# A third buffer of low parts for a ring slot, and head rows ahead of the convolution products

## What was changed

The raw part of the ring goes from 12 to 11 slots, so the ring has 14 slots, and the mixer slot gets stream chunk 13 instead of 14. `w_lo` gets a third buffer. Low part n may then be written once the chunk three split chunks earlier is used. The program order of VectorE moves with LOWS: three low parts instead of two stand in the convolution loop (after rows 5, 6 and 7), and each later one stands one split chunk earlier. In that loop the second attention step of each turn stands in front of `conv_products`.

```diff
-RAW_SLOTS = 12
+RAW_SLOTS = 11
 X_SLOT, MIXER_SLOT = RAW_SLOTS, RAW_SLOTS + 2
 SLOTS = RAW_SLOTS + 3
...
-LOWS = 2
+LOWS = 3
...
                 dve.wait_ge(glu_ready, i + 1)
                 if i == 0:
                     dve.wait_ge(conv_hist_set, 1)
+                attention(N_PAIRS + 2 * i + 1)
                 conv_products(i)
-                attention(N_PAIRS + 2 * i + 1)
                 conv_rows(i)
                 if 0 <= i - (CT - SPLITS) < LOWS:
                     low(SPLIT[i - (CT - SPLITS)])
```

## What the kernel has to compute

```
proj = x @ w_in + b_in                       # split into q | k | v | a, g
attn = sliding-window attention with sinks   # 16 heads, window 128
c    = silu(LN(causal_dwconv(a * sigmoid(g), conv_w) + conv_b))
x    = LN(ALPHA*x + concat(attn, c) @ w_out + b_out)
h    = dwconv3(x @ ffn_w_up)                 # split into hu, hg
x    = LN(ALPHA*x + (silu(hg) * hu) @ ffn_w_down)
```

## The kernel as it stood

| what | value |
|---|---|
| time, median of 3 | 572.96 us (571.02 to 573.37) |
| profiled execution: time, span of its slowest core | 568.41 us, 566.8 us |
| busy share: TensorE, VectorE, ScalarE | 97%, 81%, 66% |
| moved by the core | 184.87 MB, mean 326 GB/s |
| low part of a chunk (VectorE), high part (ScalarE) | 2251 ns, 1879 ns (means) |

### Profiler output for the unedited kernel

The page is one execution under the profiler, slowest core; times in us unless marked ns, Lnnn a source line. Parts: engine busy times, 40 slices in busy tenths (PEclk is TensorE's granted clock), DMA queues, the critical chain, the costliest instruction groups (busy, mean ns, idle before and its releaser), DMA issues.

```text
span 566.8 us, 9366 instructions; the slowest of 8 cores (565.5 to 566.8 us)
## 1 busy us (share of the span) xinstructions
PE 552.2 (97%) x2974; PEld 373.1 (66%) x2974; DVE 460.2 (81%) x578; ACT 375.9 (66%) x461; POOL 68.4 (12%) x92
## 2 busy tenths in 40 slices
PE   7899999999999999999999999999999999999997
PEld 6888889995567566666666666666666666655653
DVE  0044467899885888999999999999999999988896
ACT  0145640314985688887878887878887878777781
POOL 0300000000000314110111110111110111131110
PEclk9999999999999899999999999999999999999999
DMA  8999999999999999999999999999999999999983
GB/s 232 330 336 343 334 329 344 337 304 306 306 337 346 341 347 344 321 343 336 343 339 344 334 335 342 342 348 343 340 330 341 347 339 339 341 331 343 344 257 107
DMA packets 27853, 184.87 MB, mean 326 GB/s; under 512 B 3123, under 2 KB 3705, under 8 KB 6232
## 3 DMA queue, kind: packets, MB, share of 16 engines
q1 hardware_dynamic: 27374, 183.24, 96.3%
q10 hardware_dynamic: 432, 1.04, 0.5%
HBM read 182.65 MB, written 1.62 MB: 325 GB/s over the span
## 4 chain that ended last, share of the span: by engine, by line
PE 70%; DMA 8%; SPq 7%; DVE 6%; issue 5%; ACT 2%; DVEq 0%; ACTq 0%
PE psum L484 17%; PE psum L480 17%; PE psum L481 17%; PE psum L468 13%; DMA sb_ring<-w_down 6%; SPq L442 6%; DVE sb_w_lo L392 2%; DMA sb_ring<-w 2%; PE psum L535 1%; DVE sb_work L938 1%; PE psum L553 1%; PE psum L647 1%; PE psum L544 1%; PE psum L491 1%; PE psum L627 0%
## 5 line engine op out<-in xcount | busy, mean ns | idle before, releaser
L392 DVE TENSOR_TENSOR sb_w_lo<-sb_ring,sb_w_hi 128x2048 fp32r<-128x2048 f32 (+1 forms) x144 | 322.2, 2251 | 25.4 <-PE psum L484 14.7
L383 ACT ACTIVATE sb_w_hi<-sb_ring 128x2048 fp32r<-128x2048 f32 (+1 forms) x144 | 268.6, 1879 | 53.3 <-PE psum L484 40.3
L480 PE MATMUL psum<-sb_w_hi,sb_mix_hi 128*70 128x512 f32 (+1 forms) x404 | 158.3, 393 | 0.2 <-ACT sb_w_hi L383 0.2
L481 PE MATMUL psum<-sb_w_hi,sb_mix_lo 128*70 128x512 f32 (+1 forms) x404 | 156.8, 390 | 0.0
L484 PE MATMUL psum<-sb_w_lo,sb_mix_hi 128*70 128x512 f32 (+1 forms) x404 | 107.9, 390 | 1.8 <-DVE sb_w_lo L392 1.5
L468 PE MATMUL psum<-sb_ring 128*128 128x100 f32 (+2 forms) x832 | 102.0, 283 | 4.2 <-DMA sb_ring<-w_first 2.3
L468 PEld LDWEIGHTS psum<-sb_ring 128*128 128x128 f32 x832 | 98.8, 193 | 9.9 <-issue 9.8
L484 PEld LDWEIGHTS psum<-sb_w_lo,sb_mix_hi 128*70 128x70 f32 x404 | 55.4, 139 | 39.7 <-issue 5.6
L480 PEld LDWEIGHTS psum<-sb_w_hi,sb_mix_hi 128*70 128x70 f32 x404 | 56.7, 140 | 36.4 <-issue 1.3
L481 PEld LDWEIGHTS psum<-sb_w_hi,sb_mix_lo 128*70 128x70 f32 x404 | 56.6, 140 | 35.5 <-issue 0.8
L1122 POOL COPY sb_work<-sb_f_hist 128x8 f32<-128x8 f32 (+1 forms) x22 | 42.6, 1939 | 229.1 <-ACT sb_work L783 153.9
(11 more groups left out here) (123 smaller groups left out, 319.7 us busy)
## 6 DMA issues: line engine op xcount, KB each, us to landing
sb_ring<-w_up SPq DMA_DIRECT2D x86, 1024.0 KB, 22.9
sb_ring<-w_down SPq DMA_DIRECT2D x41, 1024.0 KB, 27.8
sb_ring<-w SPq DMA_DIRECT2D x25, 1024.0 KB, 25.7
sb_ring<-w_out SPq DMA_DIRECT2D x16, 1024.0 KB, 9.1
sb_ring<-x SPq DMA_DIRECT2D x4, 396.0 KB, 7.1
sb_ring<-w_first SPq DMA_DIRECT2D x4, 256.0 KB, 7.8
sb_ring<-w_end SPq DMA_DIRECT2D x2, 512.0 KB, 30.8
sb_ring<-w_end SPq DMA_DIRECT2D x4, 256.0 KB, 26.9
```

Of the source, the lines that this page charges most:

```text
L383: act.activation(w_hi[:, nth % SPLITS, cols], ring[:, slot(n), cols], ACT.Copy).then_inc(hi_made, 1)
L392: dve.tensor_tensor(w_lo[:, nth % LOWS, cols], ring[:, slot(n), cols], w_hi[:, nth % SPLITS, cols].bitcast(F32), ALU.subtract).then_inc(lo ...
L480: pe.matmul(out, hi, w, start=start, stop=False, skip_group_check=True)
L481: pe.matmul(out, lo, w, start=False, stop=False, skip_group_check=True)
```

## Measured

Change in run time: +6.7%.

The changed kernel takes 611.79 us (median of 5 runs) against 572.96 us before, 38.8 us more (ratio 1.0668, 95% interval 1.0632 to 1.0703). The forecast was 575.4 us with a range of 571.5 to 578.5.

The account below looks back on a forecast made before the run. The prediction took transfers to bound the kernel where the change acts. Its one nonzero term, +2.4 us at the hand-over, was added to 572.96 us to give 575.4 us, range 571.5 to 578.5.

Parts of the forecast that it names:

- The first step: Where the change acts, up to the tail: transfers bound the kernel, so transfer time lost early is not won back.
- The second step: Behind the hand-over gate: third low buffer lets VectorE make one 2.2 us low part ahead, making up for the missing slot.
- The third step: Hand-over from projection to stream: the queue dries out about one chunk, 3.08 us, sooner; net +2.4 us.
- the 0.7 us: Hand-over gate: transfer time perhaps still in the queue when the gate opened, taken off the 3.08 us.
- The moved head rows: Head rows in front of the products: touch heads 5 and 7 only, no TensorE wait worth a term, 0.
- The forecast for the other side: TensorE sets the pace to the tail: 2.2 us off its path, 570.8 us; chance of over 0.5% faster 0.15.

## Afterwards

### Why the prediction was wrong

Main cause: the third low buffer did not only add room. The constant that counts the buffers also sets how far ahead VectorE's program places the low parts, so each group's taps came to stand behind one more of them. That low part needs a high part which ScalarE makes just before the silu, and the silu waits for the taps: 2.29 us of low part and 1.71 us of taps now pass while ScalarE stands, 4.11 us for each group instead of 1.1 us. Putting the taps and the product one step earlier in the changed kernel took the median span of a core from 606.0 to 574.5 us, against 571.9 us before; putting the taps one low part later in the kernel before, with ring and buffers untouched, took it to 608.1 us, and to the same stop of 4.11 us.

- The first step was that transfers bound the kernel, so that transfer time lost early is not won back. That is true of the kernel before only at its end, and it was carried over to the changed kernel unexamined. At 3.08 us a chunk, six chunks need 18.5 us of transfer. Until 489 us the kernel before used up six in 16.9 us (a turn, from silu to silu), living on what lay in the ring; only its last three turns, 18.1 to 19.0 us, waited for transfers. In a turn of 16.89 us ScalarE waited 0.37 + 0.38 + 1.09 + 1.11 = 2.95 us. A stop of 4.11 us does not fit into that, another 0.9 us of waiting for TensorE stayed beside it, and the turn became 18.7 us. So slow a turn the transfers could follow: ScalarE waited for none in the stream (12.9 us before), and they were done 45 us before the end. Of the 43.4 us between the two profiled spans, the fifteen turns to 489 us make 280.8 - 253.5 = 27.4 us, the two turns of four chunks ahead of them 4.1 us, the time before the first silu 6.8 us, the last three turns 0.8 us and what follows 4.3 us. In that last part TensorE waits 4.7 us for a group's product.
- The second step was that the third low buffer lets VectorE make one low part ahead, which frees slots and makes up for the missing one. This is the step that failed. The move was followed at the hand-over from the projection to the stream alone, and counted as a gain. In the stream VectorE could not run ahead: there are three high buffers, a low part needs its high part, and VectorE waited for high parts 67.4 us in 48 times (8.5 us in 12 before). What the move did there was to push the taps back. At the hand-over it was no gain either. TensorE waited 1.8 us for the channel sums, a wait that all three kernels with the third buffer show (the head rows are moved in them too) and the others do not, and its granted clock was 0.66 from 140 to 145 us against 1.00 before.
- The third step was that one chunk less in flight at the hand-over costs 3.08 us less 0.7 us. The kind was right and the size too small, and the 0.7 us stands on no row. The ring slot alone cost 5.1 us (577.0 against 571.9 us); everything but the late taps together cost 2.6 us. With the slot alone gone, the queue's share was 0.94 from 95 to 108 us and 0.92 from there to 125 us, against 1.00 before, so the loss began ahead of the mixer slot. It came out at the end, where six turns instead of three waited for transfers. How much of the 5.1 us is the slot's own, and whether the third buffer gives the difference of 2.5 us back, stays open; the spread between runs is as large.
- The moved head rows were put at 0. They were not run alone. They are in the kernel that came to 574.5 us, so they are no part of the main cause.
- The forecast for the other side was a gain of 2.2 us if TensorE set the pace. TensorE was indeed no longer held by transfers, but it was held by ScalarE's high parts (22.9 us in 19 waits, 0.2 us before).

ScalarE did not overtake in any of these runs: with its silu one step later the next high part ran without a wait, with the silu in front it stood behind the 4.11 us. The Trainium skill, "PSUM — Partial Sum Buffer", Engine vs sequencer instructions, says that the queues of ScalarE, VectorE and GpSimdE are strict FIFO; for ScalarE the trace agrees.

The stop came back in each group, at the same length. The Trainium skill, "Perfetto Trace Analysis", Identifying Performance Opportunities, says that the same gap repeating on the engine that should be saturated can mean that there are too few buffers. Here it came with one buffer more, and moving one step of the order took it away (4.11 to 0.35 us): the measurement decides for the order.

### What to carry to other kernels

When a constant counts buffers, look up what else is derived from it: here it shifted one engine's program order by a step. Draw one turn of the steady loop for every engine that both gives to and takes from another, in program order, and follow the waits round it; add up what each engine has to spare in a turn (ScalarE 2.95 us here) before anything is placed in front of what it waits for. One buffer more did not help here, since the stage ahead, the high parts, could not run ahead too.

### What the runs showed of the hardware

At the very end of the changed kernel TensorE stood idle for nearly 5 us behind the late product, and its granted clock fell with it: the windows of the kernel after.

```profile
585.00:590.00 5.00, 0.46 (x1) 0.31 (x2) 3.75 (x5) 3.84 (x7) 2.29 (x2) 0.83 0.00 0
590.00:595.00 5.00, 5.00 (x13) 2.82 (x12) 2.51 (x7) 2.50 (x5) 0.00 (x0) 0.50 0.11 39
595.00:600.00 5.00, 5.00 (x21) 2.75 (x20) 3.11 (x7) 0.28 (x1) 0.00 (x0) 0.99 0.00 0
```

For about 5 us after the stop the grant is 0.50, the 1.2 GHz level, and 13 matmuls fit where 21 do after it. A late input on the last group was so paid twice. It did not go so after every stop: behind the stop of 1.8 us at the hand-over the grant was 0.66 from 140 to 145 us in this kernel, and 1.00 from 135 to 145 us in the one with the taps put back, which had the same stop.
